# Head groups of the projection stay in PSUM while they are normed and rotated; gate and activation scratch laid out partition first

**Trace summary.** How to read it: one execution, slowest core, us unless ns; L and a number is a source line. 1 busy time by engine, 2 the same in 40 slices (tenths; PEclk the granted TensorE clock), 3 DMA queues, 4 the chain that set the end, 5 groups by cost and what they waited for, 6 DMA issues and landing times.

```text
span 1929.8 us, 24608 instructions
## 1 busy us (share of the span) xinstructions
PE 1794.3 (93%) x8764; PEld 1491.8 (77%) x8767; DVE 1384.5 (72%) x2687; ACT 718.3 (37%) x1196; POOL 670.2 (35%) x416
## 2 busy tenths in 40 slices
PE   5798987998899789999989998999899999999998
PEld 4687875665544359999989998999778888888886
DVE  6845256776321119999968997996598888888886
ACT  4223323443201113446534552554244434434432
POOL 3223320000000105657666667778722222222220
PEclk9899997788899899999999999999999999999999
DMA  3122213001000404658897889889999998888993
GB/s 123 66 72 82 87 44 131 1 1 44 1 0 0 152 0 151 222 170 279 273 323 248 282 269 324 269 282 324 375 407 336 332 340 331 329 332 330 335 338 120
DMA packets 168864, 392.02 MB, mean 203 GB/s; under 512 B 13616, under 2 KB 97200, under 8 KB 166080
## 3 DMA queue, kind: packets, MB, share of 16 engines
q1 hardware_dynamic: 131728, 256.48, 39.1%
q0 software_dynamic: 36864, 134.23, 19.0%
q10 hardware_dynamic: 176, 0.07, 0.0%
HBM read 346.69 MB, written 44.04 MB: 202 GB/s over the span
## 4 chain that ended last, share of the span: by engine, by line
PE 58%; DMA 4%; POOL 3%; issue 1%; DVE 1%; ACT 0%; SPq 0%; DVEq 0%; ACTq 0%; POOLq 0%
PE psum L1760 27%; PE psum L1326 8%; PE psum L1327 8%; PE psum L1328 8%; PE psum L1353 4%; PE psum L1286 3%; POOL ul L1479 2%; DMA u<-in_u 1%; PE psum L1311 1%; DMA act_v<-act_mat 1%; DMA qT<-in_u_rows,gu 1%; POOL qT L1488 1%; DMA act_mat<-act_w 1%; DMA wq<-in_w_query 0%; POOL rows_sb L1488 0%
## 5 line engine op out<-in xcount | busy, mean ns | idle before, releaser
L1479 POOL TENSOR_TENSOR ul<-u,uh 128x1024 fp32r<-128x1024 f32 x128 | 328.7, 2571 | 541.2 <-ACT uh L1390 540.0
L1326 PE MATMUL psum<-xh_r,uh 128*128 128x384 f32 x1024 | 354.8, 346 | 20.9 <-POOL ul L1479 20.9
L1327 PE MATMUL psum<-xl_r,uh 128*128 128x384 f32 x1024 | 344.8, 337 | 0.0
L1328 PE MATMUL psum<-xh_r,ul 128*128 128x384 f32 x1024 | 344.7, 337 | 0.0
L1740 POOL DMA_INDIRECT v_row<-in_v,gv x128 | 123.5, 965 | 378.0 <-DVE psum L1818 366.4
L1326 PEld LDWEIGHTS psum<-xh_r,uh 128*128 128x128 f32 x1024 | 194.6, 190 | 24.9 <-POOL ul L1479 24.3
L1327 PEld LDWEIGHTS psum<-xl_r,uh 128*128 128x128 f32 x1024 | 194.5, 190 | 0.0
L1328 PEld LDWEIGHTS psum<-xh_r,ul 128*128 128x128 f32 x1024 | 194.0, 189 | 0.0
L1760 PE MATMUL psum<-vl,wh_rest 128*128 128x512 f32 x576 | 178.6, 391 | 0.0
L1818 DVE SCALAR_TENSOR_TENSOR psum<-v_row,w,psum 128x1024 f32<-128x1024 f32 x127 | 162.9, 1283 | 0.0
L1390 ACT CAST uh<-u 128x1024 fp32r<-128x1024 f32 x128 | 133.8, 1045 | 68.8 <-DMA u<-in_u 68.6
(11 more groups left out here) (276 smaller groups left out, 3477.9 us busy)
## 6 DMA issues: line engine op xcount, KB each, us to landing
u<-in_u SPq DMA_DIRECT2D x128, 512.0 KB, 5.1
v<-in_v SPq DMA_DIRECT2D x64, 1024.0 KB, 5.1
act_mat<-act_w SPq DMA_DIRECT2D x128, 192.0 KB, 5.1
act_v<-act_mat SPq DMA_DIRECT2D x64, 384.0 KB, 6.8
wraw<-in_w_wide SPq DMA_DIRECT2D x18, 1024.0 KB, 5.2
gate_mat<-stage SPq DMA_DIRECT2D x16, 1024.0 KB, 7.2
gate<-gate_mat SPq DMA_DIRECT2D x64, 256.0 KB, 6.5
w_out<-in_w_out SPq DMA_DIRECT2D x1, 4096.0 KB, 17.5
```

Of the source, the lines that this page charges most:

```text
L1326: nc.tensor.matmul(out, high[:, c], xh[:, c], start=(c == 0), stop=False)
L1327: nc.tensor.matmul(out, high[:, c], xl[:, c], start=False, stop=False)
L1328: last = nc.tensor.matmul(out, low[:, c], xh[:, c], start=False, stop=(c == DC - 1))
L1479: nc.gpsimd.tensor_tensor(ul[:, n % U_COLS], u[:, n % U_COLS], uh[:, n % UH_COLS].bitcast(F32), ALU.subtract).then_inc(s["u_low"], 1)
```

**Timings so far.**

| what | value |
|---|---|
| time, median of 3 runs | 1935.42 us |
| time of the profiled execution | 1931.54 us |
| its span | 1929.8 us |
| PE busy | 1794.3 us (93%) |
| VectorE busy | 1384.5 us (72%) |
| projection's matmuls, lines 592 to 594 | 137.4 + 135.8 + 134.5 us |
| GpSimd's low part of the weights, line 320 | 20 instructions, mean 4372 ns |
| GpSimd's low part of `u`, line 1479 | 128 instructions, 328.7 us |
| VectorE `hot` from `iota` and PSUM, line 1614, 128x1024 | 96 instructions, mean 1217 ns |
| `gate_mat<-stage` stores | 16 of 1024.0 KB, 7.2 us to landing |
| `gate<-gate_mat` loads | 64 of 256.0 KB, 6.5 us to landing |
| `act_v<-act_mat` loads | 64 of 384.0 KB, 6.8 us to landing |
| DMA rate over the span | 203 GB/s |

**Computes.**

```python
proj = xn @ w_in[layer]
aq, ak, av, bq, bk, bv, iq, ik, iw, gate_a, gate_b = jnp.split(proj, SPLIT_POINTS, axis=-1)
aq = apply_rope(rms_norm(aq.reshape(bsz, t_pad, 2 * A_HEADS, A_HEAD_DIM), a_q_norm_gain[layer]), cos, sin)
ak = apply_rope(rms_norm(ak.reshape(bsz, t_pad, 2 * A_HEADS, A_HEAD_DIM), a_k_norm_gain[layer]), cos, sin)
...
bq = apply_rope(rms_norm(bq.reshape(bsz, t_pad, B_HEADS, B_HEAD_DIM), b_q_norm_gain[layer]), cos, sin)
iq = jnp.concatenate([apply_rope(iq[..., :IDX_ROPE_DIM], icos, isin), iq[..., IDX_ROPE_DIM:]], axis=-1)
...
# peer_ffn
ue = jnp.take(u, expert, axis=0)
ve = jnp.take(v, expert, axis=0)
act = jax.nn.gelu(jnp.einsum('thkd,td->thk', ue, xb), approximate=False)
return jnp.einsum('thk,thkd->td', g * act, ve)
```

**Modification.** Three parts. First, the wide head groups are no longer copied to SBUF: VectorE multiplies them by the inverse root and rotates them in their PSUM bank, ScalarE writes their squares to `raw` in place of the copy, and `iq` has no ScalarE step. The next user of the bank waits for `rotated` in place of `evacuated`. Second, `gate_mat` is laid out by token block, then partition, then column: stores write one stretch for each partition, and each pair of columns is loaded by two transfers, one for each block. Third, `act_mat` has the partition ahead of the column.

```diff
+            def rotate_in_bank(out, x, c, s, half):
+                heads, r = x.shape[1], x.shape[0]
+                b = part[0:r, 1, 0:heads * 2 * half].rearrange("p (h w) -> p h w", h=heads)
+                nc.vector.tensor_tensor(b[:, :, 0:half], x[:, :, half:2 * half], bcast(s[:, 0:half], 1, heads), ALU.mult)
+                step(nc.vector.tensor_tensor(b[:, :, half:], x[:, :, 0:half], bcast(s[:, half:], 1, heads), ALU.mult))
+                step(nc.vector.tensor_tensor(x[:, :, 0:2 * half], x[:, :, 0:2 * half], bcast(c, 1, heads), ALU.mult))
+                return nc.vector.tensor_tensor(out, x[:, :, 0:2 * half], b, ALU.add)
...
-                dve.wait_ge(evacuated, n + 1)
+                if kind == "iq":
+                    dve.wait_ge(multiplied, step_slots(n))
+                else:
+                    dve.wait_ge(evacuated, TAKEN_BY_ACT[n])
...
-                xh = x.rearrange("p (h w) -> p h w", h=GROUPS)
+                xh = bank(m, STEP_BANKS[n % 6])[0:r].rearrange("p (h w) -> p h w", h=GROUPS)
...
-                head_scale(xh, GROUPS, roots)
+                head_scale(x.rearrange("p (h w) -> p h w", h=GROUPS), GROUPS, roots)
                 cg, sg = gained[kind]
-                step(rotate(oh, xh, cg[0:r, i], sg[0:r, i], HEAD // 2))
-                nc.vector.tensor_tensor(oh, oh, bcast(inv[0:r, 0:GROUPS], 2, HEAD), ALU.mult).then_inc(rotated, 1)
+                step(nc.vector.tensor_tensor(xh, xh, bcast(inv[0:r, 0:GROUPS], 2, HEAD), ALU.mult))
+                rotate_in_bank(oh, xh, cg[0:r, i], sg[0:r, i], HEAD // 2).then_inc(rotated, 1)
...
-                    nc.scalar.copy(raw[0:r, q % 2, 0:w], ps[:, 0:w]).then_inc(evacuated, 1)
...
+                        nc.scalar.activation(raw[0:r, q % 2], ps, ACT.Square).then_inc(evacuated, 1)
...
-                        pe.wait_ge(evacuated, n - 5)
+                        if STEPS[n - 6][1] in IN_BANK:
+                            pe.wait_ge(rotated, ROT_STEPS.index(n - 6) + 1)
+                        else:
+                            pe.wait_ge(evacuated, TAKEN_BY_ACT[n - 6])
...
-                sp.dma_start(d.act_mat[n], act_w[:, n % 2]).then_inc(act_stored[n % 2], 16)
+                sp.dma_start(d.act_mat[:, n], act_w[:, n % 2]).then_inc(act_stored[n % 2], 16)
...
-                sp.dma_start(d.gate_mat[part * w:(part + 1) * w, :, (i - 1) * P:i * P].rearrange("j i t -> i j t"),
+                sp.dma_start(d.gate_mat[i - 1, :, part * w:(part + 1) * w],
                              stage[:, part * w:(part + 1) * w, :]).then_inc(s["stage_stored"], 16)
...
+    def load_gates(sp, n, k):
+        for a in range(STORED):
+            sp.dma_start(gate[k][:, :, a * P:(a + 1) * P], d.gate_mat[a, :, bass.ds(n, 2)]).then_inc(loaded[k], 16)
+
+    def load_activated(sp, n, k):
+        sp.dma_start(act_w[k][:], d.act_mat[:, bass.ds(n, 2)]).then_inc(loaded[k], 16)
...
+    args["gate_mat"] = nc.dram_tensor("gate_mat", (STORED, N_KEYS, N_KEYS, P), F32, kind="Internal").ap()
+    args["act_mat"] = nc.dram_tensor("act_mat", (N_KEYS, N_KEYS, WIDTH), F32, kind="Internal").ap()
```

More of the change, by code:

```diff
@@ L67 @@
 ROT_STEPS = [n for n, (_, kind, _) in enumerate(STEPS) if kind in ROTATED]
+IN_BANK = ("ak", "aq", "iq", "bq")
+TAKEN_BY_ACT = [sum(kind != "iq" for _, kind, _ in STEPS[:n + 1]) for n in range(len(STEPS))]
 PIECES = 2
@@ L394, in rotate, with head_scale @@
                 return nc.vector.tensor_tensor(out, a, b, ALU.add)
[L396 to L400, removed]
+            def head_scale(sq, heads, k):
+                r = sq.shape[0]
                 step(nc.vector.tensor_reduce(ms[0:r, 0:heads], sq, X, ALU.add))
@@ L422, in _ @@
                     roots += 1
-                    head_scale(bk, 1, roots)
+                    sq = part[0:r, 0, 0:HEAD].rearrange("p (h w) -> p h w", h=1)
+                    step(nc.vector.tensor_tensor(sq, bk, bk, ALU.mult))
+                    head_scale(sq, 1, roots)
                     cg, sg = gained["bk"]
@@ L440, in _ @@
                     nc.vector.tensor_copy(oh[:, :, IDX_ROPE:], xh[:, :, IDX_ROPE:])
-                    rotate(oh[:, :, 0:IDX_ROPE], xh, icos[0:r, i], isin[0:r, i], IDX_ROPE // 2).then_inc(rotated, 1)
+                    rotate_in_bank(oh[:, :, 0:IDX_ROPE], xh, icos[0:r, i], isin[0:r, i], IDX_ROPE // 2
+                                   ).then_inc(rotated, 1)
                     continue
                 roots += 1
-                head_scale(xh, GROUPS, roots)
+                head_scale(x.rearrange("p (h w) -> p h w", h=GROUPS), GROUPS, roots)
                 cg, sg = gained[kind]
-                step(rotate(oh, xh, cg[0:r, i], sg[0:r, i], HEAD // 2))
-                nc.vector.tensor_tensor(oh, oh, bcast(inv[0:r, 0:GROUPS], 2, HEAD), ALU.mult).then_inc(rotated, 1)
+                step(nc.vector.tensor_tensor(xh, xh, bcast(inv[0:r, 0:GROUPS], 2, HEAD), ALU.mult))
+                rotate_in_bank(oh, xh, cg[0:r, i], sg[0:r, i], HEAD // 2).then_inc(rotated, 1)
         @block.scalar
@@ L508, in evacuate @@
                 c, kind, i = STEPS[n]
+                if kind == "iq":
+                    return
                 r = rows_of(i)
@@ L517, in evacuate @@
                         act.wait_ge(rotated, q - 1)
-                    w = SMALL if kind == "small" else WIDE
-                    nc.scalar.copy(raw[0:r, q % 2, 0:w], ps[:, 0:w]).then_inc(evacuated, 1)
[L520 to L524, removed]
+                    if kind == "small":
+                        nc.scalar.copy(raw[0:r, q % 2, 0:SMALL], ps[:, 0:SMALL]).then_inc(evacuated, 1)
+                    else:
+                        nc.scalar.activation(raw[0:r, q % 2], ps, ACT.Square).then_inc(evacuated, 1)
+                    heads = 1 if kind == "small" else GROUPS
+                    k = sum(STEPS[s][1] != "iq" for s in ROT_STEPS[:q + 1])
+                    act.wait_ge(head_ms, k)
+                    nc.scalar.activation(root[0:r, 0:heads], ms[0:r, 0:heads], ACT.Sqrt).then_inc(head_root, 1)
                 elif kind == "av":
@@ L1647 @@
 V_RING = 8
+LOADS = 16 * (2 + STORED)
 class Experts:
@@ L1696, in rounds, with load_v @@
         body(N_KEYS // RING - 1, False, True)
+    def load_v(sp, n, k):
+        sp.dma_start(v[k][:], d.v[bass.ds(n, 2)].rearrange("j i n -> i j n")).then_inc(loaded[k], 16)
+    def load_gates(sp, n, k):
[3 more added lines that the diff above has]
+        sp.dma_start(act_w[k][:], d.act_mat[:, bass.ds(n, 2)]).then_inc(loaded[k], 16)
     def load_pair(sp, n, k):
-        for dst, src in ((v[k][:], d.v), (gate[k][:, :, 0:STORED * P], d.gate_mat), (act_w[k][:], d.act_mat)):
-            sp.dma_start(dst, src[bass.ds(n, 2)].rearrange("j i n -> i j n")).then_inc(loaded[k], 16)
+        load_v(sp, n, k)
+        load_gates(sp, n, k)
+        load_activated(sp, n, k)
     def load_early(sp):
@@ L1709, in load_early @@
         load_pair(sp, 0, 0)
-        sp.dma_start(v[1][:], d.v[2:4].rearrange("j i n -> i j n")).then_inc(loaded[1], 16)
-        sp.dma_start(act_w[1][:], d.act_mat[2:4].rearrange("j i n -> i j n")).then_inc(loaded[1], 16)
+        load_v(sp, 2, 1)
+        load_activated(sp, 2, 1)
     def load_and_store(sp):
         sp.wait_ge(s["hidden"], N_KEYS)
-        sp.dma_start(gate[1][:, :, 0:STORED * P], d.gate_mat[2:4].rearrange("j i n -> i j n")).then_inc(loaded[1], 16)
+        load_gates(sp, 2, 1)
         load_pair(sp, 4, 2)
@@ L1771, in high_of_v @@
         if n % 2 == 0:
-            act.wait_ge(loaded[n // 2], 48)
+            act.wait_ge(loaded[n // 2], LOADS)
         nc.scalar.copy(gate[n // 2][:, n % 2, kept], m.stage[:, n, :]).then_inc(s["gate_kept"], 1)
@@ L1785, in body @@
                     if k % 2 == 0:
-                        act.wait_ge(loaded[k // 2], r * 48 + 48)
+                        act.wait_ge(loaded[k // 2], r * LOADS + LOADS)
                     nc.scalar.copy(gate[k // 2][:, k % 2, kept], m.stage[:, bass.ds(n, 1), :].rearrange("p o t -> p (o t)")
@@ L1797, in low_parts @@
         if k % 2 == 0:
-            dve.wait_ge(loaded[k // 2], n // RING * 48 + 48)
+            dve.wait_ge(loaded[k // 2], (n // RING + 1) * LOADS)
         dve.wait_ge(s["gate_kept"], n + 1)
@@ L1930 @@
     args["out"] = nc.dram_tensor("out", (SEQ, D), F32, kind="ExternalOutput").ap()
-    for n, tokens in (("gate_mat", STORED * P), ("act_mat", WIDTH)):
-        args[n] = nc.dram_tensor(n, (N_KEYS, N_KEYS, tokens), F32, kind="Internal").ap()
+    args["gate_mat"] = nc.dram_tensor("gate_mat", (STORED, N_KEYS, N_KEYS, P), F32, kind="Internal").ap()
+    args["act_mat"] = nc.dram_tensor("act_mat", (N_KEYS, N_KEYS, WIDTH), F32, kind="Internal").ap()
     build(nc, args)
```

**Estimate beforehand.** The prediction took TensorE to bound the kernel, busy 1794.3 of 1929.8 us. Its sum was 1935.4 - 12 (rotated heads) - 3 (`u`'s low part), about 1920 us, with 1905 to 1931 us for 8 in 10.

**Outcome.** Faster: a run takes 1.2% less time than it did.

The new kernel took 1911.66 us, the median of 4 runs (1899.65 to 1916.22), against 1934.48 us for the kernel before (4 runs, 1930.21 to 1938.04). The ratio is 0.9875 with a 95% interval of 0.9848 to 0.9901: 22.8 us faster. The profiled execution took 1911.93 us, with a span of 1910.2 us, 19.6 us under that of before.

What follows compares the result with a forecast made beforehand.

Steps and rivals of the forecast that it cites:

- That only TensorE's idle time can be won: Whole kernel: TensorE bounds it, busy 1794.3 of 1929.8 us, so only its idle time can be won.
- That VectorE's instructions were held beside GpSimd's split, and that a PSUM operand frees them,: Projection: SBUF-only add and square wait beside GpSimd's weight split, losing 8.7 and 6.3 us; one PSUM operand seems to prevent it.
- That the stalls should go: Projection: with squares on ScalarE and a PSUM operand for the remaining large instructions, VectorE's stalls beside GpSimd should go.
- That each head group costs 0.7 us less: Projection: each head group costs VectorE about 0.7 us less after the change.
- That 12 of the 21.8 us would come back: Projection: of TensorE's 21.8 us waiting in eight pieces for VectorE's rotated heads, 12 us were expected back.
- The term of 12 us: Projection: the 12 us subtracted in the forecast sum for TensorE's shorter wait for rotated heads.
- That the rest of the wait is VectorE's late start on the first chunk: Projection, first chunk: what stays of the 21.8 us is VectorE's late start, where a bank also comes free later.
- That the layouts would shorten the waits for `u`'s low part by 3 us: First expert stage: long gate-store stretches beside gathers and loads of `u` should take 3 us off TensorE's 20.9 us wait.
- The way to the other side,: Second expert stage's start: shorter, more numerous gate loads come late for `v`, first projection chunk held by banks; near 1947 us.

**Why the prediction was right, and too small.**

**The main cause of the measured outcome.** TensorE waits less for VectorE in the projection, 9.0 us in place of 23.3 us, since VectorE's instructions no longer stand still beside GpSimd's weight split; and its matmuls there take 4.2 us less, at a granted clock that no longer falls in the aq and bq chunks. The projection's last matmul starts 17.9 us sooner, of 19.6 us in the span. The cause is in the head groups in PSUM and not in the layouts: with the former alone the kernel took 1914.24 us and with the latter alone 1935.78 us, against 1934.29 us for the kernel before. Ending these stalls is enough for it: with VectorE's work as before and only an operand in PSUM the projection's last matmul started at 277.3 us, and in the new kernel at 278.5 us.

**That only TensorE's idle time can be won** is the step that failed. TensorE's busy time fell too: the same 1032 matmuls of the projection took 407.7 us before and 403.5 us after.

**That VectorE's instructions were held beside GpSimd's split, and that a PSUM operand frees them,** was said from two rows and one mean, and is shown. With VectorE's work for a head group unchanged, but an operand in PSUM, the kernel took 1914.41 us and a square ran in 0.69 us in the middle of a split of 4.62 us. With VectorE untouched and GpSimd filling with zeros in place of reading and subtracting, the held instructions fell from means of 1776 and 1474 ns to 693 ns. But the prediction counted only the add and the square, 8.7 and 6.3 us over eight steps. Half of the rotation, where the other half took 419 ns, lost 8.8 us as well (means of 1519 and 1517 ns), and the copies of the `iq` groups, with one tensor input and not two, 5.8 us (1875 against 425 ns).

**That the stalls should go** was not quite so. In the chunk of the bq heads the time lost to them fell from 11.9 to 3.9 us; what stays is the small `ms` instruction, 2.56 us in place of 0.17 in one case, whose operands are still in SBUF.

**That each head group costs 0.7 us less** was near: an undisturbed step takes 5.25 us in place of 5.85, 0.6 us less. But its worth was misjudged. With the squares on ScalarE alone and the rotation left in SBUF the kernel took 1917.9 us, 16.4 us faster, while the stalls beside GpSimd still cost 10.6 us in the bq chunk, of 11.9 before. The two halves of the change do not add up: either brings the first chunk, where VectorE is the bottleneck, from 13.3 to about 9.5 us of waits. In the aq and bq chunks TensorE comes for the heads at fixed slots and waits only for what is late: 10.0 us before, 5.8 us with the shorter work, none with the heads in PSUM.

**That 12 of the 21.8 us would come back** was near for the wait itself and too small for its worth. The wait for the rotated heads fell from 21.8 us, or 23.3 with the part put down to another line, to 9.0 us, by 12.8 or 14.3 us. What the sum lacked is a term for the clock. After a wait of 2.3 us in the kernel before, the granted clock was 0.66 in the next five microseconds; without the waits of the aq and bq chunks it stayed at 1.00 and the matmuls took 4.2 us less. The term of 12 us measured 17.9 us. What makes the clock fall stays open: the last wait of the kernel before, 2.24 us, was not followed by a low clock, and neither were waits of up to 2.4 us in the kernel with the squares on ScalarE. That the rest of the wait is VectorE's late start on the first chunk was right: all of the 9.0 us that stay lie between 50 and 110 us, and 4.7 of them are the wait for a bank that comes free later.

**That the layouts would shorten the waits for `u`'s low part by 3 us** failed. The waits were 1.6 us shorter in the new kernel and 2.2 us with the layouts alone, but the first expert stage took 659.9 us in place of 660.0, and 659.1 us with the layouts alone, where five profiles with the old layouts, the kernel before among them, spread from 659.8 to 662.6 us. The timed ratio with the layouts alone is 1.0 (0.9975 to 1.0025). Why the shorter waits bring no more stays open; TensorE was busy for 639.4 us of 660.3 in that stage. That the forecast came near the measured time owes something to luck: these 3 us, which did not come, filled part of the missing term for the clock.

**The way to the other side,** late gate loads in more and shorter pieces, hardly showed: the second expert stage took 531.7 us before and 532.5 us after. With the layouts alone it took 535.0 us, in one profile, where five profiles with the old layouts, the kernel before among them, have 531.4 to 532.3 us; near its start TensorE waited 3.4 us for the gated activations, where it waited 1.8 us in two pieces in the kernel before. A small loss by the new gate loads is neither shown nor ruled out.

The 22.8 us between the medians are 3.2 us more than between the two profiled spans. The new kernel's runs spread from 1899.65 to 1916.22 us; the stretch between projection and experts, which no edit touched, took from 341.7 to 352.9 us over all seven profiles, and 1.7 of the 19.6 us lie there. That difference is not explained by anything found in the projection.

**What to carry to other kernels.**

When VectorE is late beside a working GpSimd, look for single instructions as long as GpSimd's own, and give those an operand in PSUM, if the data lies there anyway; but check first whether a shorter chain of VectorE work alone brings the time, since here it gave 16.4 us of about 20. Where TensorE comes for a result at a fixed slot, only lateness costs, so savings of two kinds overlap and must not be added. A wait of TensorE can cost more than its length: look at the granted clock behind it, which fell after waits of 2.3 to 2.7 us here, but not after others of 2.2 to 2.4 us.

**What the runs showed of the hardware.**

- A hold needs no large operand and no second tensor input: a 128x8 instruction that reads and writes one small SBUF tile took 2.56 us in place of 0.17 and ended 0.03 us after GpSimd's split.
- Beside a GpSimd instruction that only writes (a fill of 1.81 us), VectorE's instructions with two SBUF inputs were not held (a square of 128x512 that started 1.38 us into a fill took 0.69 us), but copies and one with a single tensor input were. The timeline of the kernel in which GpSimd fills:

```profile
80.71 1.81 POOL L320 MEMSET wlo<- 128x2048 f32 x1 [7.04 <-ACT whi L470]
...
80.80 1.77 DVE L428 COPY bv<-raw 128x64 f32<-128x64 f32 x1
80.91 1.67 DVE L430 TENSOR_SCALAR iw<-raw 128x8 f32<-128x8 f32 x1
```

The Trainium skill's page "SBUF — State Buffer", section "SBUF: two separate sides", sets the two cases apart in this way: two SBUF inputs collide only with a GpSimd instruction that reads SBUF. The runs agree: the square beside a fill took 0.69 us, and one that started 1.36 us into a split took 3.82 us.

- VectorE rewrote a PSUM bank in place at nearly the speed of SBUF: 699 against 692 ns for 128x512.
